# The order of VectorE's work in the heads of mLSTM and retention

### What is the reference?

```python
# mLSTM, one head, over all pairs s <= t
d_intra = jnp.where(causal, b_t - b_s + ig_s, -jnp.inf)
m_row = jnp.maximum(jnp.max(d_intra, axis=-1), d_inter)
s = jnp.einsum('blhd,bshd->bhls', qj, kj) * jnp.exp(d_intra - m_row[..., None])
h = num / jnp.maximum(jnp.abs(den), jnp.exp(-m_row))
...
hm = jax.nn.sigmoid(mo) * head_rms(hm)
# retention, one head
s = jnp.einsum('blhd,bshd->bhls', qj, kj) * dmask[None]
...
hr = jax.nn.silu(rg) * head_rms(hr)
```

### Which lines change?

In mLSTM the loop over heads runs one step more, and the norm of head h - 1 is done between the decay argument and the weights of head h. The split of the block comes behind the weights. The mask enters by a maximum with a table, which is 0 where a key may be seen and 1e30 elsewhere (written once, into a buffer of an earlier stage), and GpSimd's multiplication is gone. In retention the weights of head h come first, then the norm of head h - 1, then the split. TensorE's and ScalarE's own orders are as before.

```diff
+            dve.tensor_scalar(later[:, :], causal[:, :], -1.0, -BIG, ALU.add, ALU.mult)
...
-            for h in range(LH):
-                lo_upto(dve, at, N["mo"] + h + 1)
-                dve.wait_ge(B["s"], h + 1)
+            for h in range(LH + 1):
+                if h < LH:
+                    lo_upto(dve, at, N["mo"] + h + 1)
+                    dve.wait_ge(B["s"], h + 1)
+                    if h:
+                        dve.wait_ge(B["W"], h)
+                    for t, (sl, c0) in enumerate(((slice(0, SEQ), 0), (slice(SEQ, TRI), P))):
+                        m = dve.scalar_tensor_tensor(out=gate_w[:, sl], in0=psG[:, 1, c0:SEQ],
+                                                     scalar=lcol[:, 0, t, h:h + 1], in1=later[:, sl],
+                                                     op0=ALU.subtract, op1=ALU.max)
+                    m.then_inc(B["seg"], 1)
                 if h:
-                    dve.wait_ge(B["W"], h)
-                for t, (sl, c0) in enumerate(((slice(0, SEQ), 0), (slice(SEQ, TRI), P))):
-                    m = dve.tensor_scalar(gate_w[:, sl], psG[:, 1, c0:SEQ], lcol[:, 0, t, h:h + 1], 0.0,
-                                          ALU.subtract, ALU.max)
-                m.then_inc(B["seg"], 1)
-                lo_upto(dve, at, N["mo"] + h + 2)
-                dve.wait_ge(B["wm"], h + 1)
-                if h:
-                    dve.wait_ge(B["o"], h)
-                dve.scalar_tensor_tensor(out=W[:, :], in0=psG[:, 0, 0:TRI], scalar=LD ** -0.5, in1=gate_w[:, :],
-                                         op0=ALU.mult, op1=ALU.mult).then_inc(B["W"], 1)
...
+                    g = h - 1
+                    dve.wait_ge(B["sq"], NT * (g + 1))
...
+                    m.then_inc(B["h"], 1)
+                if h < LH:
+                    dve.wait_ge(B["w"], h + 1)
+                    if h:
+                        dve.wait_ge(B["o"], h)
+                    dve.scalar_tensor_tensor(out=W[:, :], in0=psG[:, 0, 0:TRI], scalar=LD ** -0.5, in1=gate_w[:, :],
+                                             op0=ALU.mult, op1=ALU.mult).then_inc(B["W"], 1)
+                    lo_upto(dve, at, N["mo"] + h + 2)
...
-            for h in range(LH):
+            for h in range(LH + 1):
+                if h < LH:
+                    dve.wait_ge(B["s"], LH + h + 1)
+                    if h:
+                        dve.wait_ge(B["o"], LH + DH + h)
+                    dve.tensor_tensor(W[:, :], psG[:, 0, 0:TRI], rdec[:, h, :], ALU.mult).then_inc(B["W"], 1)
+                if h:
+                    g = h - 1
+                    head_norm_dve(dve, own, LH + DH + g, LD)
...
+                    m.then_inc(B["h"], 1)
                 lo_upto(dve, at, N["rg"] + h + 2)
-                dve.wait_ge(B["s"], LH + h + 1)
...
-                pool.wait_ge(B["w"], h + 1)
-                pool.tensor_tensor(gate_w[:, :], gate_w[:, :], causal[:, :], ALU.mult).then_inc(B["wm"], 1)
```

More of the change, by code:

```diff
@@ L1842, in build @@
         b2.close()
+        later = notyet
         grow = Y[0:LH, :, :].rearrange("p t (r n) -> p (t r) n", n=SEQ)
         G_F, G_E, G_LN, G_D, G_Q, G_I, G_B, G_CM = range(8)
-        B = sems("b2", "in x0 e gr gcolt gcol acc tap silu cp gev vone hs yv fcp s seg w wm W o sq var r h "
+        B = sems("b2", "in x0 e gr gcolt gcol acc tap silu cp gev vone hs yv fcp s seg w W o sq var r h "
                        "lt lh ll dm nm de aw at atc ssq lam dtab rtab zsq zvar zr half")
@@ new lines, in b2_dve @@
+            for h in range(LH + 1):
[9 more added lines that the diff above has]
+                    m.then_inc(B["seg"], 1)
+                if h:
+                    g = h - 1
+                    dve.wait_ge(B["sq"], NT * (g + 1))
+                    own.link(dve.tensor_copy(den[:, 0, :], PS[:, 6:8, LD]))
+                    own.link(dve.scalar_tensor_tensor(out=den[:, 1, :], in0=den[:, 0, :], scalar=-1.0, in1=den[:, 0, :],
+                                                      op0=ALU.mult, op1=ALU.max))
+                    own.link(dve.tensor_tensor(den[:, 1, :], den[:, 1, :], lcol[:, 1, :, g], ALU.max))
+                    own.link(dve.reciprocal(den[:, 2, :], den[:, 1, :]))
+                    head_norm_dve(dve, own, g, LD, den[:, 2, :])
+                    own.link(dve.tensor_tensor(den[:, 2, :], den[:, 2, :], ors[:, g, :], ALU.mult))
+                    for t in range(NT):
+                        m = dve.tensor_scalar(xn[:, t, g * LD:(g + 1) * LD], PS[:, 6 + t, 0:LD], den[:, 2, t:t + 1], None,
+                                              ALU.mult)
+                    m.then_inc(B["h"], 1)
[6 more added lines that the diff above has]
+                    lo_upto(dve, at, N["mo"] + h + 2)
@@ L2381, in b2_dve @@
                                               op0=ALU.mult, op1=ALU.mult))
-            for h in range(LH):
-                lo_upto(dve, at, N["rg"] + h + 2)
-                dve.wait_ge(B["s"], LH + h + 1)
[L2385 to L2392, removed]
+            for h in range(LH + 1):
[7 more added lines that the diff above has]
+                    head_norm_dve(dve, own, LH + DH + g, LD)
+                    for t in range(NT):
+                        m = dve.tensor_scalar(xn[:, t, g * LD:(g + 1) * LD], PS[:, 6 + t, 0:LD],
+                                              ors[:, LH + DH + g, t:t + 1], None, ALU.mult)
+                    m.then_inc(B["h"], 1)
+                lo_upto(dve, at, N["rg"] + h + 2)
             dve.wait_ge(B["h"], 2 * LH + DH)
```

### What does the profiler show before the change?

How to read it: one execution, slowest core, us unless ns; L and a number is a source line. 1 busy time by engine, 2 the same in 40 slices (tenths; PEclk the granted TensorE clock), 3 DMA queues, 4 the chain that set the end, 5 groups by cost and what they waited for, 6 DMA issues and landing times.

```text
span 1818.9 us, 24716 instructions
## 1 busy us (share of the span) xinstructions
PE 1743.5 (96%) x9514; PEld 1500.3 (82%) x9514; DVE 1226.6 (67%) x1411; ACT 869.9 (48%) x1058; POOL 121.9 (7%) x133
## 2 busy tenths in 40 slices
PE   8999958999999999999799999999999999989998
PEld 7888858888888888888678888897887788878887
DVE  6666738675766676666757666795576765467666
ACT  5444644664544444435535443574435743445343
POOL 0000091030000000000200000002000100000000
PEclk9999988998999999999889999999999999999999
DMA  8555425324555555554214556454465264436552
GB/s 260 185 187 191 156 93 163 117 99 134 183 185 187 190 178 197 193 180 133 93 56 159 198 191 207 141 184 139 162 204 167 95 219 150 171 118 224 192 184 92
DMA packets 213392, 298.26 MB, mean 164 GB/s; under 512 B 12421, under 2 KB 168650, under 8 KB 213322
## 3 DMA queue, kind: packets, MB, share of 16 engines
q1 hardware_dynamic: 213258, 297.27, 49.9%
q10 hardware_dynamic: 64, 0.02, 0.0%
HBM read 296.21 MB, written 1.05 MB: 163 GB/s over the span
## 4 chain that ended last, share of the span: by engine, by line
PE 84%; issue 5%; POOL 4%; DVE 3%; ACT 2%; DMA 1%; SPq 0%; DVEq 0%; POOLq 0%; ACTq 0%
PE PS L440 25%; PE PS L446 13%; PE PS L341 11%; PE PS L342 11%; PE PS L396 7%; PE PS L360 3%; POOL hrow L1323 2%; PE PS L431 1%; PE PS L432 1%; PE PS L433 1%; PE PS L335 1%; PE PS L337 1%; PE PS L336 1%; PE PS L729 1%; ACT whi L319 1%
## 5 line engine op out<-in xcount | busy, mean ns | idle before, releaser
L319 ACT ACTIVATE whi<-raw 128x2048 fp32r<-128x2048 f32 (+3 forms) x283 | 534.3, 1890 | 424.4 <-PE PS L446 309.6
L324 DVE TENSOR_TENSOR wlo<-raw,whi 128x2048 fp32r<-128x2048 f32 (+3 forms) x283 | 638.4, 2259 | 146.6 <-ACT whi L319 146.1
L440 PE MATMUL PS<-XT,whi 128*128 128x512 f32 x2016 | 506.8, 394 | 3.0 <-DVE XT L822 3.0
L440 PEld LDWEIGHTS PS<-XT,whi 128*128 128x128 f32 x2016 | 368.2, 190 | 72.5 <-issue 3.6
L446 PEld LDWEIGHTS PS<-XT,wlo 128*128 128x128 f32 x2016 | 274.4, 191 | 19.4 <-DVE wlo L324 0.6
L446 PE MATMUL PS<-XT,wlo 128*128 128x256 f32 x2016 | 281.2, 283 | 0.2 <-DVE wlo L324 0.2
L342 PE MATMUL PS<-whi,aT 128*128 128x512 f32 x400 | 156.3, 391 | 0.0
L341 PE MATMUL PS<-whi,aT 128*128 128x512 f32 x400 | 156.2, 390 | 0.0
L431 PE MATMUL PS<-XT,whi 128*128 128x256 f32 x352 | 101.3, 288 | 27.4 <-DVE wlo L324 27.2
L341 PE MATMUL PS<-whi,XT 128*128 128x512 f32 (+2 forms) x320 | 125.2, 393 | 0.1
L342 PE MATMUL PS<-whi,XT 128*128 128x512 f32 (+2 forms) x320 | 122.2, 383 | 0.0
(11 more groups left out here) (435 smaller groups left out, 2313.8 us busy)
## 6 DMA issues: line engine op xcount, KB each, us to landing
raw<-in_w_in SPq DMA_DIRECT2D x112, 512.0 KB, 4.5
raw<-in_ffn_w_up SPq DMA_DIRECT2D x88, 512.0 KB, 4.5
raw<-in_ffn_w_down SPq DMA_DIRECT2D x88, 512.0 KB, 4.0
raw<-in_ffn_w_gate SPq DMA_DIRECT2D x87, 512.0 KB, 4.5
raw<-in_ssm_w_in SPq DMA_DIRECT2D x48, 512.0 KB, 4.5
raw<-in_w_ffn_in SPq DMA_DIRECT2D x44, 512.0 KB, 4.2
raw<-in_w_ffn_out SPq DMA_DIRECT2D x22, 512.0 KB, 4.2
raw<-in_ssm_w_out SPq DMA_DIRECT2D x16, 512.0 KB, 4.0
```

The source lines that it names most:

```text
L319: act.activation(whi[s][:, 0:size], raw[s][:, 0:size], ACT.Copy).then_inc(hi_done, 1)
L324: dve.tensor_tensor(wlo[s][:, 0:size], raw[s][:, 0:size], whi[s][:, 0:size].bitcast(FP32), ALU.subtract).then_inc(lo_done, 1)
L440: return pe.matmul(o, whi[n % SLOTS][:, sl], XT[:, k, :, :].rearrange("p a n -> p (a n)"), start=(k == 0), stop=False)
```

### How fast was the old version?

| what | us |
|---|---|
| median time | 1820.92 |
| time of the profiled execution | 1820.64 |
| its span | 1818.9 |
| TensorE busy | 1743.5 (96%) |
| VectorE busy | 1226.6 (67%) |
| ScalarE busy | 869.9 (48%) |
| GpSimd busy | 121.9 (7%) |
| stretch of mLSTM's heads, 1231 to 1272: TensorE busy | 37.96 of 41.00 |
| stretch of retention's heads, 1518 to 1553: TensorE busy | 33.90 of 35.00 |
| GpSimd's mask multiplication, 4 times: least, median, most | 1.27, 1.86, 2.43 |
| `gate_w` on VectorE, both parts; `W` on VectorE | 0.74; 0.56 |
| norm of head 0 on VectorE, first to last instruction | 1241.15 to 1244.38 |

### What happened to the run time?

About level: a run takes 0.23% less time than it did.

The changed kernel takes 1816.86 us (median of 11 runs, 1814.45 to 1818.95); the kernel before, timed beside it, 1820.92 us (11 runs, 1819.75 to 1822.68). The ratio is 0.9977, with a 95% interval of 0.9968 to 0.9987: 4.1 us less, between 2.4 and 5.8 us.

What follows compares the result with a forecast made beforehand. The prediction took the kernel as bound by TensorE, busy 96% of the span. mLSTM's 3.5 us and retention's 1.35 us made 4.9 us together: 1820.9 - 4.9 = 1816.0 us, range 1814.0 to 1818.3.

Steps and rivals of the forecast that it cites:

- What TensorE's waits are worth: mLSTM's loop over heads: 3.0 us of TensorE's waits for VectorE's weights, priced at 3.7 us because the matmul pipeline also drains.
- The third head: mLSTM's loop: ScalarE's gate, split and table load still leave the weights about 0.1 us late, so 0.2 us is taken off.
- no longer waits for the norm: mLSTM's loop: head 1's decay can begin with the scores at 1242.4; weights end near 1247.0, TensorE needs them at 1247.7.
- The prediction's own way to a slower kernel: mLSTM: the norm between decay and weights makes weights later in three heads, about 0.8 us each: 1823 us; slower, chance 0.03.
- Retention: Retention's loop: TensorE's one 1.1 us wait, behind a split waiting for ScalarE, goes; 1.35 us with the drain.
- at moments when nobody waits: Mask by a maximum and table made once: well under 1 us of VectorE, when no engine is waiting.
- the later stages simply move forward: After both loops: VectorE has slack, so later stages should start earlier by what the loops gained; no separate size.

### Why was the prediction right, and where a step of it missed?

The cause. What was gained is the time that TensorE had waited for VectorE's weights in the two loops over heads: 3.68 us in mLSTM and 1.37 us in retention. In mLSTM it came from two of the change's three parts. With the mask moved into the maximum alone, mLSTM's heads took 2.97 us less; with the low-part split moved behind the weights alone, 2.57 us; with both and the norm in its old place, 3.69 us and the kernel 1816.5 us, like the whole change (3.68 us, 1816.9 us). With the norm moved and the mask gone, but the split ahead of the weights, mLSTM was 0.46 us slower than before and the kernel took 1821.6 us (1821.1 before). The parts overlap because the old delay was one of both: GpSimd's multiplication took 2.43 us beside the split and 1.01 us without it.

What TensorE's waits are worth. The prediction took 3.0 us of listed waits in mLSTM and priced them at 3.7 us, since the starts of the heads lay further apart than the waits explain; it left 0.2 us in the third head and forecast a gain of 3.5 us. The way of pricing was right and the size a little low: mLSTM shortened by 3.68 us with 0.17 us left in the third head, so the waits had cost 3.85 us. The prediction measured the waits against the first head's 8.93 us, while a later head without a wait takes 8.90, and it took 1.1 us for the fourth head, which lost 1.17. The waits alone would have given a fifth less than was gained. The traces show what makes up the difference: without a wait the matmuls on values start 0.16 us before the record of the last projection matmul ends, and their first pair takes 0.60 us, after a wait 0.70. In the second head 0.90 us of wait and these 0.26 us are the 1.16 us that it lost.

The third head. It was forecast to keep about 0.2 us, since ScalarE's gate, split and table load set its exponential. Right: 9.07 us against 8.90 in the second head. A head in which another engine ends last gains little from reordering VectorE: with the split moved alone it took 10.15 us, from 10.42, and the difference is GpSimd's shorter multiplication; with the mask gone alone it took 9.43. The section "What ACT_TABLE_LOAD costs" of the Trainium skill's page "ScalarE: Activation LUTs" gives 1283 ns for a load and about 1380 ns of drain besides. The trace agrees on the load (1.28 us), but the exponential starts 1.29 us after the load does, and the load 0.02 us after the work before it, so no such drain is seen here.

The decay that "no longer waits for the norm". The prediction named this as one of the steps that shorten VectorE's way to the weights. It came true in the trace: the decay argument starts 2.2 us into the second head and not at 4.1. As a cause it was wrong. The norm now stands in front of the weights instead, and those are ready later (6.6 us into the head) than with the norm in its old place and the rest of the change kept (6.0 us). The sum was right because it compared the end of the chain with TensorE's need at 7.5 us; it did not ask what each part contributes. The prediction's own way to a slower kernel, that the norm makes the weights later than before, is what happened where the split stayed ahead of them: the weights were ready at 8.8 us, against 8.5 before, and mLSTM took 3.43 us more than with the mask gone and the norm in its old place. The split behind the weights is what makes the norm's new place harmless. What the norm's move does with the mask still on GpSimd was not tried.

Retention. Forecast 1.35 us, measured 1.37 us (33.25 to 31.88). The three kernels with the new order take 31.87 to 31.88 us there, the three with the old one 33.22 to 33.25. Here the norm's move and the split's were not tried apart, but the trace before tells them apart. In the third head, where TensorE waited, the norm was over at 1534.37 and VectorE stood idle for 2.29 us until ScalarE had the high part; the weights came behind the split:

```profile
1533.49 0.88 DVE L2390 TENSOR_SCALAR xn<-PS,ors 128x256 f32<-128x256 f32 x2 [0.81 <-POOL ors L2443]
1536.65 2.29 DVE L324 TENSOR_TENSOR wlo<-raw,whi 128x2048 fp32r<-128x2048 f32 x1 [2.29 <-ACT whi L319]
1538.86 0.55 DVE L2387 TENSOR_TENSOR W<-PS,rdec 128x384 f32<-128x384 f32 x1
...
1539.46 0.70 PE L1871 MATMUL PS<-RV,W 128*128 128x256 f32 x2 [1.10 <-DVE W L2387]
```

After, the weights of this head start when the scores are there, and the split waits for ScalarE behind them:

```profile
1530.15 0.56 DVE L2394 TENSOR_TENSOR W<-PS,rdec 128x384 f32<-128x384 f32 x1 [3.52 <-PE PS L1866]
...
1533.85 2.29 DVE L324 TENSOR_TENSOR wlo<-raw,whi 128x2048 fp32r<-128x2048 f32 x1 [1.38 <-ACT whi L319]
...
1535.42 0.60 PE L1872 MATMUL PS<-RV,W 128*128 128x256 f32 x2
```

So it was the split, as the prediction said, and not the norm.

The table. The prediction put the cost of the maximum and of the table that it needs "at moments when nobody waits". For the maximum this was right: the decay argument takes 0.74 us with it as without. For the table the step failed: writing it takes 0.35 us of VectorE, the work behind it starts 0.26 us later, and the way from the split ahead of it to the first head grew from 52.81 to 53.06 us. In the four kernels that write the table the way is 53.06 to 53.08 us, in the two that don't 52.81 and 52.82. VectorE works almost without a break in that stage (from the table at 1181 to the last split ahead of the heads, at 1229, it waits once, 0.23 us), so the delay stays until TensorE needs a low-part split at 1208.7: there it waits, listed with 0.32 us, and with 0.32 to 0.51 us in all four kernels that write the table. The two that don't have no listed wait of a matmul in this stage.

The sum. 4.9 us was forecast, the loops gave 5.05, the table took 0.25, and the medians differ by 4.1 us with an interval of 2.4 to 5.8. The prediction's 1816.0 us lies 0.9 us below the median, less than one execution differs from another. Outside the loops and beside the table the traces lose another 1.0 us: 0.5 us upstream, within what kernels with the same code there show, and 0.5 us between and behind the loops, where the prediction let the later stages simply move forward and the cause is open. That the forecast missed the median by so little says nothing about these small terms.

### What carries over to other kernels?

When an engine works through its queue in order, list what stands ahead of the one result that another engine waits for, and move behind it whatever has time; here a 2.3 us split that nobody wanted for another head. Judge such a move by the moment at which the result is wanted: a result that is ready earlier than that gains nothing, so a change made of three moves may owe all of its time to two, and the third may cost time where one of them is missing, as the norm's move did by 3.4 us with the split still in front. And a small one-time instruction is only free where its engine has idle time in that stage.

### What did the runs show of the hardware?

The same multiplication of 128 x 384 on GpSimd took 1.01 us with no low-part split of VectorE beside it, 1.27 us where it overlapped the last 0.4 us of a split, and 2.43 us where it overlapped the last 1.6 us. The middle case:

```profile
1255.36 2.29 DVE L324 TENSOR_TENSOR wlo<-raw,whi 128x2048 fp32r<-128x2048 f32 x1 [0.26 <-ACT whi L319]
...
1257.24 1.27 POOL L2420 TENSOR_TENSOR gate_w<-gate_w,causal 128x384 f32<-128x384 f32 x1 [3.90 <-ACT gate_w L2100]
```

Subtracting the overlap leaves 0.87 us in both of the latter cases, a little less than the 1.01 us, while the split itself took 2.28 to 2.29 us throughout: the multiplication behaves as if its work began only when the split was done. The section "Who interferes with whom" of the Trainium skill's page "SBUF — State Buffer" says that a VectorE instruction with two inputs in SBUF contends with a GpSimd instruction that reads SBUF, that the lock is exclusive, and that the order of issue decides who is blocked. The trace agrees: each time the multiplication was the one issued second, and it was held up for the whole overlap (0.41 us and 1.56 us).
